# The two sums at the end of the scan's back rotation move from VectorE into TensorE's y products

## The diff under test

The four products of the back rotation are written to four planes of `Hst`, with the sign of the third turned, and the two sums fall away. `y_of` multiplies C by all four planes and adds them in the bank: 16 matmuls instead of 8 for four tiles. The copy of the last states adds two planes with ScalarE's bias. GpSimd waits for `h_ready` (the last product) in place of `turn_used` (the first sum). The forward sums are made in place in `M1`, and the scans write `M2`. The sample columns of the two new planes are zeroed once. The buffers are laid out anew, still five of `Hst`, one of them in the part of the arena kept for `gT`.

```diff
         c = Carver(arena, rest_at)
         turn = [c(2, TP), c(2, TP)]
         turn_tmp = [c(2, TP), c(2, TP)]
-        M1, M2, Wt, Gs = c(2, TP), c(2, TP), c(2, TP), c(2, TP)
+        M1 = c(2, TP)
         NHST = 5
-        Hst = [c(2, T) for _ in range(NHST)]
-        assert c.at <= rest_at + 7168
+        Hst = [c(4, T) for _ in range(NHST - 1)]
+        assert c.at <= rest_at + REST_N
+        c = Carver(arena, gT_at + T)
+        Hst.append(c(4, T))
+        M2 = c(2, TP)
+        assert c.at <= x1_at
...
             def keep_last(j):
 
                 act.wait_ge(h_ready, j + 1)
-                nc.scalar.activation(fin[:, :, :, j], Hst[j % NHST][:, :, TP - 1:T], ACT.Copy).then_inc(fin_copied, 1)
+                hst = Hst[j % NHST]
+                for z in range(2):
+                    nc.scalar.activation(fin[:, z, 0, j:j + 1], hst[:, z, TP - 1:TP], ACT.Identity, bias=hst[:, 2 + z, TP - 1:TP])
+                nc.scalar.activation(fin[:, :, 1:, j], hst[:, 0:2, TP:T], ACT.Copy).then_inc(fin_copied, 1)
 
             for n in range(NW):
                 if n == PARAMETERS_AT[0][0]:
...
             for j in range(NJ):
                 b = j % 2
                 if j >= 2:
-                    pool.wait_ge(turn_used, j - 1)
+                    pool.wait_ge(h_ready, j - 1)
                 A = [turn_table[:, z, j, 16:33].unsqueeze(2).broadcast_to([P, 17, 16]) for z in range(2)]
                 B = [turn_table[:, z, j, 0:16].unsqueeze(1).broadcast_to([P, 17, 16]) for z in range(2)]
...
                 pool.engine_nop().then_inc(turn_ready, 1)
 
 
-            pool.wait_ge(turn_used, NJ)
+            pool.wait_ge(h_ready, NJ)
             for h in range(NH):
                 b = h % 2
-                if h == 1:
-                    pool.wait_ge(h_ready, NJ)
                 pool.wait_ge(G_ready, h + 1)
                 if h >= 2:
                     pool.wait_ge(att_done, 8 * (h - 1))
...
                 pe.wait_ge(h_ready, 4 * i + 4)
                 if i >= 1:
                     pe.wait_ge(y5_ready, i)
-                for z in range(2):
+                for q in range(4):
                     for a in range(4):
-                        ins = pe.matmul(PB[6][32 * a:32 * a + 32, 0:T], CT[z][:, i, 32 * a:32 * a + 32], Hst[(4 * i + a) % NHST][:, z, :],
-                                        start=(z == 0), stop=(z == 1), tile_position=(0, 32 * a))
+                        ins = pe.matmul(PB[6][32 * a:32 * a + 32, 0:T], CT[q % 2][:, i, 32 * a:32 * a + 32], Hst[(4 * i + a) % NHST][:, q, :],
+                                        start=(q == 0), stop=(q == 3), tile_position=(0, 32 * a))
                 ins.then_inc(h_used, 1)
 
             def parameters(n):
...
                 TTo(v_tok[0:TT[2], 2, m * CB:(m + 1) * CB], v[:, 0, :], v[:, 1, :], ALU.add).then_inc(v_summed, 1)
 
 
+            for hst in Hst:
+                step.add(nc.vector.memset(hst[:, 2:4, TP:T], 0.0))
             for j in range(NJ):
                 b = j % 2
                 hst = Hst[j % NHST]
...
                 step.add(TTo(hst[:, 0, TP:T], re[:, TP:T], Zs[:, 0, :, j], ALU.add))
                 TTo(hst[:, 1, TP:T], im[:, TP:T], Zs[:, 1, :, j], ALU.add).then_inc(bu_read, 1)
                 step.settle()
-                step.add(TTo(Wt[:, 0], M1[:, 0], M2[:, 0], ALU.add))
-                step.link(TTo(Wt[:, 1], M1[:, 1], M2[:, 1], ALU.subtract))
+                step.add(TTo(M1[:, 0], M1[:, 0], M2[:, 0], ALU.add))
+                step.link(TTo(M1[:, 1], M1[:, 1], M2[:, 1], ALU.subtract))
                 for z in range(2):
-                    step.add(nc.vector.tensor_tensor_scan(Gs[:, z], sc5[:, 0, j:j + 1].broadcast_to([P, TP]), Wt[:, z], 0.0,
+                    step.add(nc.vector.tensor_tensor_scan(M2[:, z], sc5[:, 0, j:j + 1].broadcast_to([P, TP]), M1[:, z], 0.0,
                                                           ALU.mult, ALU.add))
                 step.settle()
-                step.add(TTo(M1[:, 0], Gs[:, 0], cos, ALU.mult))
-                step.add(TTo(M1[:, 1], Gs[:, 1], cos, ALU.mult))
-                step.add(TTo(M2[:, 0], Gs[:, 1], sin, ALU.mult))
-                step.add(TTo(M2[:, 1], Gs[:, 0], sin, ALU.mult))
-                step.settle()
-                TTo(hst[:, 0, 0:TP], M1[:, 0], M2[:, 0], ALU.subtract).then_inc(turn_used, 1)
-                TTo(hst[:, 1, 0:TP], M1[:, 1], M2[:, 1], ALU.add).then_inc(h_ready, 1)
+
+                step.add(TTo(hst[:, 0, 0:TP], M2[:, 0], cos, ALU.mult))
+                step.add(TTo(hst[:, 1, 0:TP], M2[:, 1], cos, ALU.mult))
+                step.add(STT(hst[:, 2, 0:TP], M2[:, 1], -1.0, sin, ALU.mult, ALU.mult))
+                TTo(hst[:, 3, 0:TP], M2[:, 0], sin, ALU.mult).then_inc(h_ready, 1)
 
                 for i in ((j - 5) // 4,) if j % 4 == 1 and j > 1 else (N5 - 1,) if j == NJ - 1 else ():
                     dve.wait_ge(h_used, i + 1)
```

More of the change, by code:

```diff
@@ L102, in hymba_step @@
         ring = sb("ring", [P, 6, SLOT])
-        AR_N = 5 * N5 * T + KD * T + 2 * 33 * NJ + 8536
+        REST_N = 7200
+        AR_N = 5 * N5 * T + KD * T + 2 * 33 * NJ + REST_N + 1368
         arena = sb("arena", [P, AR_N])
@@ L158, in hymba_step @@
         Btmp = [c(NJ, C5), c(NJ, C5)]
-        assert c.at == rest_at + 7168
+        assert c.at <= rest_at + REST_N
+        c.at = rest_at + REST_N
         Zs, fin = c(2, NS, NJ), c(2, 1 + NS, NJ)
@@ L271, in hymba_step @@
             "proj_done proj_read v_summed g_done g_read silu_done")
-        bu_done, bu_read, turn_ready, turn_used = sems("bu_done bu_read turn_ready turn_used")
+        bu_done, bu_read, turn_ready = sems("bu_done bu_read turn_ready")
         h_ready, h_used, y5_ready, fin_copied = sems("h_ready h_used y5_ready fin_copied")
```

## What the kernel has to compute

```python
_, _, h_re, h_im = lax.associative_scan(_s5_combine, (a_re, a_im, bu_re, bu_im), axis=1)
y = (jnp.einsum('gcp,btgp->btgc', C_re.astype(f32), h_re)
     - jnp.einsum('gcp,btgp->btgc', C_im.astype(f32), h_im))
y = y.reshape(b, t, S5_WIDTH) + D_skip.astype(f32) * uf
return y, h_re[:, -1], h_im[:, -1]
```

## The kernel as it stood

| quantity | value |
|---|---|
| time, median of 3 | 1865.99 us |
| span of the profiled execution | 1859.5 us |
| PE, DVE, ACT, POOL busy, whole span | 80%, 32%, 15%, 16% |
| 145 to 170 us: PE, DVE, POOL busy | 22.13, 24.26, 14.01 of 25 us |
| 220 to 245 us: PE, DVE, POOL busy | 24.68, 24.59, 13.48 of 25 us |
| 295 to 320 us: PE, DVE, POOL busy | 18.99, 24.69, 13.17 of 25 us |
| DVE L1499, scalar_tensor_tensor 128x280 | 500 ns mean |

### Its profile

One profiled execution on the slowest core, in us unless ns is written; L12 is line 12 of the kernel. 1 busy time (PEld: TensorE's weight loads), 2 busy tenths in 40 slices (PEclk: granted clock), 3 DMA queues, 4 the chain that ended last, 5 costly groups with the idle time before them and its releaser, 6 DMA issues.

```text
span 1859.5 us, 19166 instructions
## 1 busy us (share of the span) xinstructions
PE 1491.5 (80%) x7437; PEld 845.5 (45%) x7437; DVE 589.6 (32%) x1466; ACT 274.7 (15%) x501; POOL 292.6 (16%) x402
## 2 busy tenths in 40 slices
PE   6898898879989996887777777878777788787780
PEld 5676666667757774432333333323333333333230
DVE  2789999856653223100100101001001001010015
ACT  2100001233330000110111111111111111111011
POOL 0055555433300000000000000000000000000006
PEclk9999899999998997998989999988988887899895
DMA  9333222433516444899999999999999999999964
GB/s 286 110 110 117 91 91 91 127 114 118 162 36 198 145 177 161 328 393 399 377 393 368 363 396 378 383 383 379 373 376 371 383 383 376 389 383 388 362 261 149
DMA packets 253053, 505.25 MB, mean 272 GB/s; under 512 B 23572, under 2 KB 99556, under 8 KB 233708
## 3 DMA queue, kind: packets, MB, share of 16 engines
q1 hardware_dynamic: 235788, 493.74, 73.7%
q0 software_dynamic: 5200, 9.19, 1.6%
q10 hardware_dynamic: 12016, 1.66, 0.6%
HBM read 503.18 MB, written 26.28 MB: 285 GB/s over the span
## 4 chain that ended last, share of the span: by engine, by line
DMA 35%; PE 25%; SPq 6%; DVE 1%; POOL 1%; issue 1%; ACT 0%; POOLq 0%; ACTq 0%; DVEq 0%
DMA ring<-in_w_up_dram 34%; PE bank L1254 16%; PE bank L1184 6%; SPq L378 6%; PE bank L1275 1%; PE bank L893 1%; DMA ring<-expert_rows 0%; PE bank L1151 0%; PE bank L1134 0%; POOL arena L855 0%; POOL arena L856 0%; PE bank L1162 0%; DVE arena L1791 0%; PE bank L1204 0%; PE bank L1221 0%
## 5 line engine op out<-in xcount | busy, mean ns | idle before, releaser
L1254 PE MATMUL bank<-ring,arena 128*64 128x512 f32 x2048 | 512.1, 656 | 149.1 <-DMA ring<-in_w_up_dram 149.1
L1254 PEld LDWEIGHTS bank<-ring,arena 128*64 128x64 f32 x2048 | 199.6, 150 | 434.6 <-issue 434.6
L1275 PE MATMUL bank<-ring,arena 128*64 128x512 f32 x1024 | 270.3, 689 | 19.0 <-DVE arena L1778 19.0
L1773 DVE SCALAR_TENSOR_TENSOR arena<-arena,gcol 64x512 f32<-64x512 f32 x32 | 23.8, 744 | 712.8 <-ACT arena L718 712.8
L923 PE MATMUL bank<-arena,ring 128*128 128x280 f32 x768 | 193.8, 413 | 4.0 <-ACT arena L573 2.6
L923 PEld LDWEIGHTS bank<-arena,ring 128*128 128x128 f32 x768 | 149.0, 196 | 47.5 <-issue 8.6
L1275 PEld LDWEIGHTS bank<-ring,arena 128*64 128x64 f32 x1024 | 83.2, 156 | 182.6 <-issue 182.6
L832 POOL DMA_INDIRECT expert_rows<-arena,idx_dst x32 | 29.5, 921 | 799.6 <-ACT arena L723 799.6
L723 ACT ACTIVATE arena<-bank 64x512 f32<-64x512 f32 x128 | 75.9, 593 | 342.5 <-PE bank L1275 341.4
L1184 PE MATMUL bank<-ring,arena 128*128 128x256 f32 x512 | 115.5, 387 | 0.0
L1221 PE MATMUL bank<-ident,arena 64*128 64x64 f32 x721 | 67.2, 242 | 57.6 <-DVE arena L1773 44.8
(11 more groups left out here) (333 smaller groups left out, 1406.9 us busy)
## 6 DMA issues: line engine op xcount, KB each, us to landing
ring<-in_w_down_dram SPq DMA_DIRECT2D x64, 2048.0 KB, 21.0
ring<-in_w_gate_dram SPq DMA_DIRECT2D x64, 2048.0 KB, 19.5
ring<-in_w_up_dram SPq DMA_DIRECT2D x64, 2048.0 KB, 22.6
ring<-in_w_in_dram SPq DMA_DIRECT2D x20, 2048.0 KB, 8.3
ring<-in_w_out_dram SPq DMA_DIRECT2D x8, 2048.0 KB, 9.5
ring<-in_s_w_glu_dram SPq DMA_DIRECT2D x2, 2048.0 KB, 8.3
arena<-v_samples SPq DMA_DIRECT2D x8, 512.0 KB, 4.3
ring<-expert_rows SPq DMA_DIRECT2D x4, 1024.0 KB, 9.1
```

The source lines that it names most:

```text
L1254: ins = pe.matmul(PB[b][at:at + CAP, :], xgT[b][:, kk, :], slot(s, KD // 2)[:, k, :], start=(kk == 0), stop=(kk == KD - 1))
L1275: ins = pe.matmul(PB[2 + cc // 2][at:at + CAP, :], hT[:, f, :], slot(4 + half, KF // 2)[:, k, cc * 512:(cc + 1) * 512], start=(f == 0), st ...
```

## A guess before measuring

The prediction took VectorE to set the scan stage's pace: 21 us saved, less 4 for TensorE-bound tiles, less 2 at the end, about 14 to 15 us. It expected 1852 us, range 1843 to 1861.

## On the chip

The kernel now needs 1.3% less time.

The kernel after took 1840.66 us (median of 4 runs, 1835.96 to 1841.7), the kernel before 1864.16 us beside it (median of 4). The ratio is 0.9872, with a 95% interval of 0.9852 to 0.9891: 1.3% faster, 23.5 us by the medians.

The account below looks back on a forecast made before the run.

Parts of the forecast that it names:

- VectorE sets the pace of the 32 tiles: Scan stage, about 105 to 361 us: VectorE is busy some 24.5 of every 25 us and sets the tiles' pace.
- The saving per tile: Scan tiles: two closing sums and a settle removed, about 0.75 us less VectorE time, net 0.65 us, times 32: 21 us.
- Two surcharges: VectorE's scan tiles: 0.07 us more for the scalar_tensor_tensor, and 0.1 us taken back for GpSimd's later rotation.
- The scalar_tensor_tensor: Third product of each scan tile on VectorE: charged 0.07 us more, 0.50 us for the one in the table.
- GpSimd's later start: Scan tiles: rotation starts 0.35 us later, on the last product, and slows VectorE's arena instructions; 0.1 us taken back.
- TensorE's limit: Scan stage: TensorE binds first in f and q tiles, gain 1.5 instead of 2.6 us per four tiles; 4 us off.
- The doubling itself: Scan stage: eight more y matmuls per four tiles, 1.15 us on top of 1.15, some 8 us over the stage.
- a stall on the freed buffer in each group of four tiles: VectorE's tile 4k+1 waits for the H buffer: 3 to 4 us per group, GpSimd's overlap grows, giving 1869 us.
- The end of the stage: Last y products, on the path to the GELU, grow by about 2 us.
- the gain would reach the end: After the scan stage: everything is shifted whole, expert loads start when their slots come free; no loss charged.

## Afterwards

### Why the prediction was wrong: the saved time was all there, and TensorE took none of it back

**The main cause of the gain was named rightly: VectorE sets the pace of the 32 tiles, and each tile lost two sums and a settle** (a wait of VectorE for its own last writes). With the two sums alone put back on VectorE, everything else of the change kept, the kernel took 1866.39 us, as the kernel before (ratio 1.0017, 0.9996 to 1.0038). The period of a tile, from the start of its first VectorE instruction to that of the next tile's, is 6.91 us without them, 7.71 us before and 7.74 us with them put back.

**The saving per tile was mis-sized: 0.65 us forecast, 0.80 us measured.** The forecast took 0.75 us off VectorE and gave 0.1 us back to GpSimd. Between the kernel with the sums put back and the kernel after lie 7.74 - 6.91 = 0.83 us: two issue intervals of 0.36 us and a settle of 0.1 us. Two surcharges in the sum hardly exist. The scalar_tensor_tensor was charged 0.07 us over a product and takes 435 ns, as the products do. GpSimd's later start was charged 0.1 us; made alone in the kernel before, it cost 0.65 us over 31 periods, 0.02 us each. The two overcharges are 0.07 and 0.08 us, over 31 periods 0.15 x 31, about 4.7 us.

**The step whose mechanism failed is TensorE's limit: 4 us were taken off because TensorE would bind in the tiles without extra VectorE work, and nothing was lost there.** There the forecast had four tiles gain 1.5 us; they went from 31.00 us (130.81 to 161.81 us in the kernel before) to 27.85 us (128.86 to 156.71 us in the kernel after). The forecast took TensorE's recorded waits on VectorE, 24.7 us, for all of its room. It had more, and needed less, than that.
- TensorE's pace was read from a kernel in which waiting slowed it. TensorE's timeline of the kernel before, around one wait:

```profile
141.41 11.59 PE L923 MATMUL bank<-arena,ring 128*128 128x280 f32 x48
155.87 1.21 PE L940 MATMUL bank<-arena,ring 32*128 32x280 f32 x8 [2.87 <-DVE arena L1481]
157.01 7.62 PE L923 MATMUL bank<-arena,ring 128*128 128x280 f32 x24
164.56 1.15 PE L951 MATMUL bank<-arena,ring 128*32 128x280 f32 x16
165.64 5.93 PE L923 MATMUL bank<-arena,ring 128*128 128x280 f32 x24
```

- The same 24 projection matmuls took 7.62 us behind the wait and 5.93 us later; from 158 to 161 us the granted clock was 0.50, half of 2.4 GHz. The four tiles from 140.27 to 171.50 us took TensorE 31.23 us with a recorded wait of 2.87 us, so 28.4 us without it. With y from two planes in the kernel after, the same matmuls took 26.60 us (126.74 to 153.34 us), at clock 1.00 and without a wait. The 1.8 us between are almost all slow clock.
- The clock fell so behind each of the kernel before's six longest waits (2.66 to 5.46 us). Behind the three longest of them (4.12, 3.91 and 5.46 us) the input products of two tiles, one product pair, took 2.24 us instead of 1.21. Against the same matmuls at full clock they cost 1.6 to 3.2 us each, by estimate about 13 us in all, and this adds to the 24.7 us of recorded waits. In the kernel after the waits are short: the clock from 120 to 340 us is 0.99 against 0.94, and the large projection matmuls average 402 ns against 422.
- At full clock four tiles take TensorE 154.03 - 126.49 = 27.54 us in the kernel after, with the doubled y products in it, and VectorE 27.85 us. The forecast's 1.5 us of gain assumed 31.0 - 1.5, some 29.5 us, for TensorE. The doubling itself was charged 1.15 us per group of four tiles and cost 0.95 us (2.10 against 1.15).

Two more runs agree. Taking half of the y matmuls away from the kernel after left it at 1841.87 us (0.9876 of before, beside 0.9872), and doubling them in the kernel before left that at 1865.37 us (1.001): TensorE's added work costs nothing in either. It is close, though. From the timeline of the kernel after:

```profile
133.49 2.10 PE L958 MATMUL bank<-arena,ring 128*32 128x280 f32 x32
...
135.83 0.44 DVE L1485 TENSOR_TENSOR arena<-bank,arena 128x272 f32<-128x272 f32 x1
```

The first y products end at 133.49 + 2.10 = 135.59 us, and the tile that needs their buffer starts at 135.83 us, 0.24 us later; before, 5.0 us lay between (133.56 and 138.59). With the y matmuls doubled once more VectorE waited 2.0 us at that very place, and started 0.22 us after the y products' end (138.25 and 138.47 us). So of the 0.24 us hardly any is left over, by modelled matmul ends. The way in which the forecast could have ended on the other side, a stall on the freed buffer in each group of four tiles, is thus real, and this kernel just missed it in its first group.

This is the kernel before's busy time and granted clock from one long wait on (PE, PEld, DVE, ACT, POOL, then PEclk, DMA share, GB/s):

```profile
220.30:226.00 5.70, 5.68 (x16) 3.87 (x17) 5.60 (x11) 0.00 (x0) 1.94 (x3) 0.50 0.64 206
226.00:232.00 6.00, 6.00 (x37) 4.18 (x36) 5.90 (x15) 0.00 (x0) 3.78 (x6) 0.98 0.00 1
```

TensorE is busy throughout in both and does less than half as many matmuls in the first: a busy share says nothing of room unless the clock is read beside it. The page "TensorE: Matmul & The Clock Gate" of the Trainium skill, in "Part 1: The HAM clock gate", puts it as "the default state is throttled, and activity releases the throttle"; these rows agree, 0.50 behind a wait of 4.12 us and then 0.98 with steady work.

**The end of the stage was charged 2 us and paid 0.1.** The last y products, on the path to the GELU, were to grow from 1.99 us to twice that. They took 2.09 us, behind a wait of 2.33 us where it had been 3.97 us. The kernel after's timeline, against the 1.99 us for half as many before:

```profile
334.53 2.09 PE L958 MATMUL bank<-arena,ring 128*32 128x280 f32 x32 [2.33 <-DVE arena L1502]
```

Granted clock around them: 0.79 from 355 to 363 us before, 1.00 from 332 to 340 us after. The 1.99 us was the slow-clock price of 8 matmuls, and the other y products before had taken 1.15 us. With the y matmuls doubled in the kernel before, where the wait stayed at 3.93 us, the last ones took 3.17 us, 1.2 us more: even there it was not 2.

**That the gain would reach the end was right.** The output projection starts 23.8 us earlier and the medians differ by 23.5 us. Of the forecast's 14 to 15 us, with the 4.7 us of surcharges, the 4 us for TensorE and the 2 us at the end put back, come about 25 us. The trace has 24.9 us from the first tile's start to the last one's and 0.1 us lost at the end. The profiled run after started its first tile 1.1 us later (102.42 against 101.33 us); this start lay between 101.33 and 103.19 us over all the profiled runs, before and after alike, so it is not put down to the change.

### What to carry to other kernels

Where one engine is back to back in a loop and the others wait for it, each of its instructions is worth its issue interval times the trips; read the period from the starts of one instruction over successive trips, for record lengths overlap. When the engine that waits is TensorE, it can have more room than its waits add up to: in the kernel before, its matmuls ran at half clock for some us behind each of its six longest waits (2.66 to 5.46 us). So take its work from a stretch at clock 1.00 and compare the two periods, not the idle sums. Before moving work to it, look also at which buffer it frees and how long before its next use.

### What the runs showed that was not expected

- GpSimd's work slows the sums and scans that VectorE runs beside it, at a cost that hardly depends on which of them it meets. Shifted by 0.36 us it took 0.22 us off one forward sum's record and put 0.19 us on each of the two scans'. These records overlap one another; by the starts the period changed by 0.02 us. The instructions that read a bank and arena (L1476, mean 431 ns) are not slowed, though GpSimd is at work beside them (from 267.05 us in the timeline, the tile starting at 267.46); the forward sum with both inputs in arena is (L1484, 874 ns, against 442 ns for L1494 of the same shape). The page "GPSIMD Engine Reference" of the Trainium skill, in "Key points", says that GpSimd shares its SBUF interfaces with VectorE, with contention for "DVE instructions [...] with two SBUF inputs"; the trace agrees.
- The length of the last wait alone does not tell whether the clock falls. In the kernel after, waits of 2.32 and 2.29 us left it at 1.00 (239 to 246 and 283 to 290 us), and behind one of 1.40 us it was 0.50 from 300 to 303 us. With half the y matmuls, one wait of 2.50 us left it at 1.00 (209 to 216 us) and another of 2.50 us was followed by 6 us at 0.50. Nor need the first matmuls show it: behind the wait of 2.87 us in the kernel before, the product pair still took 1.21 us and only the projection matmuls after it were slow.
- Time that TensorE is spared need not turn up as waiting. With half the y matmuls it was freed of 0.95 us per four tiles, 6.6 us over the seven groups ahead of the last, and its recorded waits grew by 2.5 us; behind one of them a product pair and 24 projection matmuls took 10.20 us (239.49 to 249.69 us) instead of 7.00 (239.21 to 246.21 us in the kernel after).
